# Expert rows of each sequence's first tile gathered during its routing, and the gather slots of the second attention dealt out anew

### Which function is being tuned?

```python
def peer(h, w_query, sub_keys_1, sub_keys_2, expert_u, expert_v):
    ...
    def chunk(xc):                                   # 128 tokens
        q = (xc @ w_query).reshape(TOK_CHUNK, PEER_HEADS, 2, PEER_HALF)
        s1 = jnp.einsum('thd,hkd->thk', q[:, :, 0], sub_keys_1, ...)
        s2 = jnp.einsum('thd,hkd->thk', q[:, :, 1], sub_keys_2, ...)
        v1, i1 = lax.top_k(s1, PEER_TOPK)
        v2, i2 = lax.top_k(s2, PEER_TOPK)
        cand = (v1[..., :, None] + v2[..., None, :]).reshape(TOK_CHUNK, PEER_HEADS, PEER_TOPK * PEER_TOPK)
        vals, ids = lax.top_k(cand, PEER_TOPK)
        ...
        experts = e1 * N_KEYS + e2
        g = jax.nn.softmax(vals, axis=-1)
        u = jnp.take(expert_u, experts, axis=0)
        vv = jnp.take(expert_v, experts, axis=0)
        a = jax.nn.gelu(jnp.einsum('td,thkd->thk', xc, u), approximate=False) * g
        return jnp.einsum('thk,thkd->td', a.astype(vv.dtype), vv)

def encoder(x, c, ...):                              # called for x_prompt, then for x_sample
    h = rms_norm(x, g_norm_mix[l]) * (1.0 + scale1) + shift1
    mix = token_mixers(h, l, ...)                    # differential attention, dilated attention, gates, w_out
    x = x + (gate1 * mix).astype(x.dtype)
    h = rms_norm(x, g_norm_ffn[l]) * (1.0 + scale2) + shift2
    ff = peer(h, w_query[l], sub_keys_1[l], sub_keys_2[l], expert_u[l], expert_v[l])
    x = x + (gate2 * ff).astype(x.dtype)
    return rms_norm(x, g_final)
```

### Which lines change?

The first tile of each sequence (tiles 0 and 4) is gathered during the routing of its own sequence. VectorE writes the experts and shares of that tile straight into their buffers in SBUF, head by head, and GpSimd waits for `listed`, one count for each head. Routing has 32 slots, 4 a head: the first 6 hold the last groups of the sequence before (nothing, in sequence 0), the next 26 the first groups of the own tile, and its last 6 groups (`rest`) follow behind routing. The v rows of tiles 0 and 4 are summed on TensorE. Beside `attend(1)` up to routing there are 90 groups of tiles 1 to 3 in place of 112, dealt out anew: 3 for a head of differential attention in place of 4, 10 for a pair of dilated attention in place of 11, and so on. `gather_alone` has three tiles. TensorE's query products of a head are issued one head ahead in routing, and the first unit of the next attention head is scored within the last units of the head before. The next sequence's first norm moves behind routing.

```diff
+class RouteHooks:
+    def __init__(self, before, own, s):
+        self.before, self.own, self.tile = Hooks(before if s else None), Hooks(own), NT * s
+    def of_slot(self, i, b, k):
+        if isinstance(i, int) and i == 0:
+            if 4 * b + k < OVER:
+                return self.before, 0, GPT - OVER + 4 * b + k, self.tile - 1
+            return self.own, 0, 4 * b + k - OVER, self.tile
+        return self.own, 4 * i + 2 * b - OVER // 2, k, self.tile
...
+    def rest(self):
+        for n in range(GPT - OVER, GPT):
+            self.own.front(0, n, self.tile)
+            self.own.back(0, n, self.tile)
+        self.own.end(self.tile)
...
-    at = {0: (0, 2, 4, 6, 7), 1: (0, 1, 1), 2: (0, 1, 1)}[g]
-    before = 11 * pair + (0, 5, 8)[g]
+    at = {0: (0, 2, 4, 6), 1: (0, 1, 1), 2: (0, 1, 1)}[g]
+    before = 10 * pair + (0, 4, 7)[g]
...
-DIL_HOOKS = 11 * PAIRS - GPT
+OVER = 6
+DIFF_HOOKS = 3 * HEADS
+MERGE_HOOKS = DIFF_HOOKS + 10 * PAIRS - 2 * GPT
+GATE_HOOKS = MERGE_HOOKS + PAIRS
+OUT_HOOKS = GATE_HOOKS + 3 * C // 2
+POST_HOOKS = OUT_HOOKS + C - 2
+assert POST_HOOKS + 4 == GPT - OVER
...
+def head_pairs(eng, tallies, per_turn, last=True):
+    yield 0
+    with turns(eng, HEADS // 2 - (1 if last else 2), tallies, per_turn) as i:
+        yield i + 1
+    if not last:
+        yield HEADS // 2 - 1
...
+        def sum_banks(tile):
+            return (O, XV) if tile % NT == 0 else ((O, PV), (S[0], S[1]))[tile % 2]
...
 GpSimd:
-                    pool.wait_ge(record_out[j], 16 * HEADS * (s + 1))
-                tile_loads(NT * s)
+                tile = NT * s
+                pool.dma_start(h2_tile[:, tile % 2, :], h2_d[tile]).then_inc(tile_in[tile % 2], 16)
+                pool.wait_ge(listed, HEADS * s + 1)
+                gather_u(tile, 0, 0)
...
+                with pool.Fori(1, HEADS - 1) as head:
+                    for r in range(3):
+                        gather_u(tile, head, r + 1)
+                        gather_v(tile, head, r)
+                    pool.wait_ge(listed, head + (HEADS * s + 2))
+                    gather_u(tile, head, 4)
+                    gather_v(tile, head, 3)
...
 TensorE, routing:
+                hook = RouteHooks(None, gather(NT * s), s)
+                query(0, 0)
+                query(0, 1)
+                key_scores(0, 0)
+                key_scores(0, 1)
+                for i in head_pairs(pe, t, {**IN4, PA: 2, XA: 2, S[0]: 2, S[1]: 2}, last=False):
+                    for b in range(2):
+                        final = isinstance(i, int) and 2 * i + b == HEADS - 1
+                        for j in range(2):
+                            if not final:
+                                query(1 - b, j)
+                            hook.back_from_begin(i, b, j)
+                            if not final:
+                                key_scores(1 - b, j)
+                        for k in range(2, 4):
+                            hook.back_from_begin(i, b, k)
...
 VectorE, differential attention:
+                        elif not last:
+                            dve.wait_ge(z_in[1 - j], turn * 16 + s * Z_PER_SEQ)
+                            unit_max(0, 1 - j)
...
-                        if tile < NT - 1:
-                            hook.front(h * (NT // 2), tile, 0)
-                        if tile == NT - 1:
-                            hook.front(h * (NT // 2), tile, 0)
-                        hook.back(h * (NT // 2), tile, 0)
+                        if tile < NT - 1:
+                            hook.front(*hook.of_head(turn, j, tile), 1)
+                        if tile < NT - 1:
+                            hook.back(*hook.of_head(turn, j, tile), 1)
...
 VectorE, routing:
-                for i in rounds(bool(hooks), dve, HEADS // 2, t,
-                                {S[0]: 2, S[1]: 2, "rec": 2, "step": 48}):
+                beside_route = RouteHooks(beside, alone(NT * s), s)
+                for i in head_pairs(dve, t, {S[0]: 2, S[1]: 2, "rec": 2, "step": 48}):
                     for b in range(2):
                         for j in range(2):
-                            hook.front(i * 2, 16 + 2 * b + j, 3)
-                            hook.back(i * 2, 16 + 2 * b + j, 3)
+                            beside_route.front(i, b, j)
+                            beside_route.back(i, b, j)
...
+                        beside_route.front(i, b, 2)
+                        beside_route.back(i, b, 2)
...
+                        beside_route.front(i, b, 3)
+                        beside_route.back(i, b, 3)
...
+                        dve.tensor_copy(experts[:, 0, ds((2 * i + b) * K16, K16)], expert_f[:, 0:K16])\
+                            .then_inc(listed, 1)
...
+                        dve.tensor_scalar(shares[:, 0, ds((2 * i + b) * K16, K16)], gexp[:, 0:K16], grec[:, 0:1],
+                                          None, ALU.mult)
...
-            gather_alone(dve, alone, t, {"step": 4, **EVERY_SUM})
+            gather_alone(dve, alone)
```

More of the change, by code:

```diff
@@ L121, in key_tiles, with rounds @@
     return range(max(tile - 1, 0), min(tile + 2, NT))
[L124 to L129, removed]
+def rounds(written_out, eng, count, tallies, per_turn):
+    if written_out:
+        yield from range(count)
+    else:
+        with turns(eng, count, tallies, per_turn) as i:
+            yield i
+def head_pairs(eng, tallies, per_turn, last=True):
[4 more added lines that the diff above has]
+        yield HEADS // 2 - 1
 def heads_of_attention(eng, tallies, per_turn, head):
@@ L157, in front @@
             last = isinstance(group, int) and group == GPT - 1
-            pair = (NT * self.seq + tile) * GPT // 2 + base + k // 2
-            self.gather[1]((NT * self.seq + tile) * GPT + group, pair, group, k % 2, tile % 2, last)
+            pair = tile * GPT // 2 + base + k // 2
+            self.gather[1](tile * GPT + group, pair, group, k % 2, tile % 2, last)
     def back(self, base, k, tile):
@@ L163, in back, with end, of_head @@
             group = 2 * base + k
-            pair = (NT * self.seq + tile) * GPT // 2 + base + k // 2
-            self.gather[2]((NT * self.seq + tile) * GPT + group, pair, group, k % 2, tile % 2)
+            pair = tile * GPT // 2 + base + k // 2
+            self.gather[2](tile * GPT + group, pair, group, k % 2, tile % 2)
+    def end(self, tile):
+        if self.gather:
+            self.gather[3](tile, tile // NT, tile % NT, tile % 2)
+    @staticmethod
+    def of_head(turn, j, k):
+        return (3 * turn - 5, k + 1) if j else (3 * turn - 3, k)
     def front_on(self, n, tile):
@@ L379, in build, with summed_on_pe @@
         BANKS = [PA, XA, PV, XV, *S, O, VB]
-        SUMS = ((O, PV), (S[0], S[1]))
-        EVERY_SUM = {bank: 1 for pair in SUMS for bank in pair}
+        def sum_banks(tile):
+            return (O, XV) if tile % NT == 0 else ((O, PV), (S[0], S[1]))[tile % 2]
+        TILE_IN = [sum(16 if n % NT == 0 else 48 for n in range(tile % 2, tile + 1, 2)) for tile in range(SEQS * NT)]
+        def summed_on_pe(tile, n):
+            return n - (NT - 1) * GPT * (tile // NT)
         consts_in = sem("consts_in")
@@ L423, in build @@
         record_out = [sem(f"record_out{j}") for j in range(2)]
+        listed = sem("listed")
         tile_in = [sem(f"tile_in{j}") for j in range(2)]
@@ L693, in gather_front, with gather_back_of, gather_back @@
                 pass
[L695 to L703, removed]
+            def gather_back_of(tile):
+                def gather_back(n, pair, group, p, b):
+                    for k in range(GS):
+                        j = p * GS + k
+                        pe.wait_ge(vdiag_ready, summed_on_pe(tile, n) * GS + k + 2)
+                        pe.wait_ge(v_in[j], (pair + 1) * 16)
+                        for half, bank in enumerate(sum_banks(tile)):
+                            mm = pe.matmul(bank[:, :], vdiag[:, k, :], vrows[:, j, half * F:(half + 1) * F],
+                                           start=False, stop=False, skip_group_check=True)
+                        mm.then_inc(v_read[j], 1)
+                return gather_back
             def gather_end(tile, s, row, b):
-                for bank in SUMS[b]:
+                for bank in sum_banks(tile):
                     pe.matmul(bank[:, :], zeros[:, :], gfin[:, 0:F], start=False, stop=True,
@@ L954, in attend, with query, key_scores @@
                             used[bank].up()
+                hook = RouteHooks(None, gather(NT * s), s)
+                def query(b, j):
+                    bank = (PA, XA)[j]
+                    chunk_landed(2 * b + j)
+                    pe.wait_ge(bank.emptied, used[bank].n)
+                    product(bank, lambda c: w[:, 2 * b + j, c * P:(c + 1) * P], lambda c: hT[:, c, :], C,
+                            first=(j == 0))
+                def key_scores(b, j):
+                    pe.wait_ge((PA, XA)[j].emptied, used[(PA, XA)[j]].n)
+                    pe.wait_ge(S[j].emptied, used[S[j]].n)
```

(51 more changed lines are left out.)

252 lines of the change are left out of this document (138 added, 114 removed).

### What did one profiled run look like?

How to read it: one execution, slowest core, us unless ns; L and a number is a source line. 1 busy time by engine, 2 the same in 40 slices (tenths; PEclk the granted TensorE clock), 3 DMA queues, 4 the chain that set the end, 5 groups by cost and what they waited for, 6 DMA issues and landing times.

```text
span 4996.7 us, 37990 instructions
## 1 busy us (share of the span) xinstructions
PE 3496.4 (70%) x9014; PEld 1620.9 (32%) x9014; DVE 2886.6 (58%) x6434; ACT 1022.6 (20%) x2280; POOL 2670.9 (53%) x2857
## 2 busy tenths in 40 slices
PE   8999998976576677767379525325667776767676
PEld 2445553433233333333224212212222222222222
DVE  1342113028889998888888889994444444344433
ACT  1343231010033333333111011101111111111111
POOL 0000000000077767888878885327777777777776
PEclk9999998998787777877679757667888888888888
DMA  7222221231298889999989997539999999999998
GB/s 258 58 57 57 60 60 43 67 115 39 60 343 313 312 302 320 347 348 357 316 309 364 364 342 254 190 125 325 337 340 344 335 338 347 336 339 336 348 332 306
DMA packets 475547, 1267.42 MB, mean 254 GB/s; under 512 B 56729, under 2 KB 186169, under 8 KB 473121
## 3 DMA queue, kind: packets, MB, share of 16 engines
q0 software_dynamic: 298016, 1084.36, 59.6%
q1 hardware_dynamic: 175680, 176.51, 11.4%
q10 hardware_dynamic: 1728, 5.24, 0.3%
HBM read 1251.11 MB, written 14.84 MB: 253 GB/s over the span
## 4 chain that ended last, share of the span: by engine, by line
POOL 35%; issue 24%; DVE 22%; PE 15%; DMA 2%; ACT 2%; POOLq 1%; DVEq 0%; SPq 0%; ACTq 0%
POOL vrows L627 18%; POOL urows L615 12%; DVE vsum L1345 5%; PE bank_pv L680 4%; PE bank_pa L680 4%; DVE urows L1306 3%; POOL pad_p L594 2%; POOL experts_now L608 2%; PE bank_xv L680 1%; PE bank_xa L680 1%; DVE region L1510 1%; DMA vrows<-in_expert_v,experts_now 1%; DVE region L1682 1%; DVE region L1694 1%; DVE region L1684 1%
## 5 line engine op out<-in xcount | busy, mean ns | idle before, releaser
L1306 DVE CUSTOM_DVE_ANT_0 urows<-urows,h_tile 128x1024 f32<-128x1024 f32 x1024 | 1238.7, 1225 | 961.3 <-DMA urows<-in_expert_u,experts_now 943.7
L627 POOL DMA_INDIRECT vrows<-in_expert_v,experts_now x1024 | 1220.4, 1192 | 273.1 <-issue 239.7
L615 POOL DMA_INDIRECT urows<-in_expert_u,experts_now x1024 | 1100.3, 1074 | 319.1 <-issue 318.4
L680 PE MATMUL bank_pa<-hT,w 128*128 128x512 f32 x1792 | 853.2, 632 | 206.5 <-DMA w<-in_w_query 138.8
L603 POOL DMA_DIRECT2D experts_tile<-experts x8 | 5.0, 630 | 1422.7 <-DMA shares<-share 1422.7
L701 PE MATMUL bank_s<-vrows,vdiag 128*128 128x512 f32 x1024 | 554.9, 704 | 236.7 <-DMA vrows<-in_expert_v,experts_now 214.8
L1345 DVE SCALAR_TENSOR_TENSOR vsum<-vrows,weights,vsum 128x1024 f32<-128x1024 f32 x512 | 658.8, 1287 | 80.7 <-DMA vrows<-in_expert_v,experts_now 67.7
L680 PEld LDWEIGHTS bank_pa<-hT,w 128*128 128x128 f32 x1792 | 358.2, 204 | 670.7 <-issue 596.7
L701 PE MATMUL bank_o<-vrows,vdiag 128*128 128x512 f32 x512 | 322.6, 717 | 311.2 <-DMA vrows<-in_expert_v,experts_now 300.1
L701 PEld LDWEIGHTS bank_s<-vrows,vdiag 128*128 128x128 f32 x1024 | 226.1, 227 | 565.5 <-issue 432.0
L1035 ACT ACTIVATE vdiag<-ident,weights 128x128 f32<-128x128 f32 x512 | 166.5, 391 | 1152.7 <-DVE weights L1323 1113.9
(11 more groups left out here) (255 smaller groups left out, 3628.9 us busy)
## 6 DMA issues: line engine op xcount, KB each, us to landing
w<-in_w_heads SPq DMA_DIRECT2D x120, 512.0 KB, 6.7
w<-in_w_merge SPq DMA_DIRECT2D x48, 512.0 KB, 4.0
w<-in_w_query SPq DMA_DIRECT2D x32, 576.0 KB, 4.9
urows<-in_expert_u,experts_now POOLq DMA_INDIRECT x1024, 6.1
vrows<-in_expert_v,experts_now POOLq DMA_INDIRECT x1024, 6.3
urows<-in_w_ada SPq DMA_DIRECT2D x8, 1536.0 KB, 7.7
vrows<-in_w_ada SPq DMA_DIRECT2D x8, 1536.0 KB, 8.6
w<-in_w_out SPq DMA_DIRECT2D x16, 512.0 KB, 6.8
```

The lines of the kernel that those rows point to most:

```text
L615: pool.indirect_dma_start(out=urows[:, h * GS + k, :], out_offset=None, in_=ins["expert_u"], in_offset=bass.IndirectOffsetOnAxis(ap=now[:, ...
L627: pool.indirect_dma_start(out=vrows[:, h * GS + k, :], out_offset=None, in_=ins["expert_v"], in_offset=bass.IndirectOffsetOnAxis(ap=now[:, ...
L680: mm = pe.matmul(out, lhsT(c), rhs(c), start=(c == 0), stop=(c == n - 1))
L1306: dve.tensor_tensor_reduce(urows[:, j, :], urows[:, j, :], h2_tile[:, b, :], 1.0, 0.0, ALU.mult, ALU.add, dots[:, p, k:k + 1]).then_inc(u_ ...
```

### What were the times without the change?

| | before |
|---|---|
| median of 3 runs | 4993.8 us |
| the profiled execution, device time | 4998.55 us |
| its span in the profile | 4996.7 us |
| PE busy | 3496.4 us (70%) |
| DVE busy | 2886.6 us (58%) |
| ACT busy | 1022.6 us (20%) |
| POOL busy | 2670.9 us (53%) |
| moved by DMA | 1267.42 MB, mean 254 GB/s |
| granted TensorE clock, mean | 0.833 |

### What happened to the run time?

Change in run time: -4.2%.

The changed kernel took 4785.2 us, the median of four runs (4783.3 to 4786.2), against 4994.8 us: the ratio is 0.958, with a 95% interval of 0.9565 to 0.9602. The profiled execution spans 4780.9 us, 215.8 us less than before.

What follows compares the result with a forecast made beforehand. The prediction took the kernel from 1360 us on to be bound by its gathers, with two stretches of idle DMA engines to fill: 4994 - 175 - 120 + 15, about 4715 us, with a range of 4645 to 4795 us.

Steps and rivals of the forecast that it cites:

- The first hole: Sequence 0's routing, DMA engines idle: gathers start about 205 us earlier, VectorE sets the pace at 0.85 of DMA rate, 175 us gained.
- The second hole: Sequence 1's routing, DMA engines 0.57 busy: 16 groups more for some 50 us more, about 150 us, cut to 120 us.
- Beside attention 22 groups are gone, and VectorE and the DMA engines fall in the same proportion: Beside attention: 22 groups fewer lower VectorE (83% busy) and DMA load alike; each group counted at about 12.4 us of transfers.
- Run-on units give little there: Beside attention: scoring the next head's first unit within the head before gives little; no size was put on it.
- Tile 0's sums leave VectorE, TensorE has room: Tile 0's gathers: moving its sums to TensorE takes 128 x 1.29 = 165 us off VectorE, and TensorE has room.
- The 15 us that the prediction took off its gain for serial tails: Behind routing: serial tails were put at 15 us, added to the forecast time.
- The way to a slower kernel: Both routings: fixed slots make VectorE, TensorE and GpSimd wait, 8 us in each of 64 slots, 5030 us; slower: 0.03.

### Why was the prediction right, and which step was mis-sized?

The prediction of 4715 us, in a range of 4645 to 4795 us, held the measured 4785 us, and the direction and the main mechanism, idle DMA engines filled with gathers, were right. The gain was put at 279 us and came out at 210 us, and that it stayed in the range is in part luck: one term was about 82 us too high, and others that were too low made up for some of it (the end of the kernel, by 38 us).

The main cause of the outcome is that two stretches in which the DMA engines stood idle are now filled with gathers, while the bytes are the same. Most of the kernel's second part is set by 1074 MB of gathered rows, at 337 to 350 GB/s in its long stretches. In the routing of sequence 0 the DMA engines were 0.14 busy and are now 0.93 to 0.98, and in that of sequence 1 they were 0.57 and are now 0.95 (3200 to 3500 us). With sequence 0's first tile gathered behind its routing, all else kept, the kernel took 4965.5 us in place of 4785.2 us; with sequence 1's first tile behind its routing it took 4951.2 us. The Trainium skill, page Perfetto Trace Analysis, section Optimization Strategy, says that where a kernel has several regimes, each with its own most-contended engine, interleaving them may help. This trace agrees: in the kernel before, sequence 0's routing had VectorE 0.89 busy beside DMA engines at 0.14, and the gathers alone had VectorE 0.41 busy beside DMA engines at 0.93.

Point by point:

- **The first hole, gathers some 205 us earlier in sequence 0, was put at 175 us.** The first head was listed at 1174 us in place of the expected 1155 us, and 32 groups cost 251 us there in place of 406 us at the price of the gathers alone: 156 us. Part of the late start is not the gathers' doing: with the tile gathered behind its routing the first head was listed just as late, 48 us after the start of routing against 32 us before; which part of the new order does that, no run tested. The prediction had VectorE setting the pace at 0.85 of the DMA rate, though its own 322 us of transfers in 350 us make 0.92. VectorE was 0.87 busy there and the DMA engines about 0.96, and from 1200 to 1500 us VectorE's largest wait was for u rows, 23 us in 26 waits: the transfers set the pace, at 51.5 us for a head of four groups. The size was nearly right.
- **The second hole, in sequence 1's routing, was put at 120 us and gave 115 us, partly by luck.** The prediction had 16 groups more for 50 us more; it was 88 us more (463.9 us against 375.6 us). That would be 38 us off, but for the 28 us that it took off for engines near their limits, and the group's price of 12.7 us for 12.4 us. VectorE was to set the pace; from 3200 to 3500 us it was 0.84 busy and the DMA engines 0.95.
- **"Beside attention 22 groups are gone, and VectorE and the DMA engines fall in the same proportion" is the step that was mis-sized.** It put the saving at the full price of 22 groups, 279 us at 12.7 us each; the stretches fell by 198 us, so about 82 us were missing, more than the whole error of the sum. Its row for attention, DMA engines 0.97 and VectorE 0.83 busy, lies in dilated attention. Differential attention, which held 32 of the groups, read 0.88 and 0.92 before: there VectorE's work and its waits set the time of a head, and no wait of VectorE was for a transfer. So its 8 groups gave back 49 us, 6.2 us for each, in place of 102 us. A head with three groups took 53.5 us, one with four 60.7 us: VectorE's 10.1 us of a group were saved, and its idle time rose from 5.1 to 8.1 us a head. The fixed slots leave VectorE waiting between the last group of one head and the first of the next, up to 3.3 us for TensorE's scores and 3.7 us for ScalarE's root, and GpSimd, which is at most two groups ahead, stopped gathering there: the DMA share fell from 0.88 to 0.77.

  That a slot costs less there, a run shows: with four groups a head put back and eight fewer in the dilated stretch, and nothing else changed, the kernel took 4751.8 us, 33 us less, and differential attention grew by 49 us for its 8 groups while the dilated stretch, 0.96 busy on the DMA engines, fell by 86 us.

  In the changed kernel itself the dilated stretch gave up 4 groups and fell by 69 us, more than the 51 us of their price. The merge, gates, projection and norm gave up 10 groups and fell by 79 us in place of 127 us. There VectorE's largest waits were for transfers before (43 us in all) and are for TensorE's products now (58 us in two places), and between 2700 and 2900 us TensorE is 0.96 busy at a granted clock of 0.98: TensorE seems to bound this stretch now, but no run changed it to test that.
- **"Run-on units give little there" was right.** With the run-on undone the kernel took 4787.6 us, the same. It shortens the differential attention of sequence 1 by 8 us and lengthens the work ahead of sequence 0's routing by 12 us, where a head took 36.8 us in place of 35.0 us.
- **"Tile 0's sums leave VectorE, TensorE has room" was right and matters.** With these sums on VectorE the kernel took 4881.3 us: a head of routing 0 went from 51.5 to about 68 us, with VectorE up to 0.97 busy. So about 96 of the 210 us hang on moving the sums (112 us, if each kernel is compared with the kernel before beside it). As TensorE was 0.79 to 0.91 busy there with them, at a granted clock of 0.93 to 0.96, the room was not large.
- **The 15 us that the prediction took off its gain for serial tails were not seen.** The end even fell by 23 us more than its 26 groups are worth, about the 24 us that the kernel before lost between its last list and its first group of sequence 1.
- **The way to a slower kernel, 8 us of waits for each of 64 slots, did not come.** After the first, a head of routing took 49 to 54 us against 50 us for its four groups of transfers at 12.4 us each, at most 5 us for four slots. The price was also added up wrongly: 64 times 8 us are 512 us, which on top of 4715 us make 5227 us; 5030 us would need some 5 us a slot.

Behind the sum stands the rate of the transfers. The Trainium skill, page DMA: Bandwidth & Descriptors, section Where 436 GB/s comes from, has HBM reads into SBUF bound near 358 GB/s for a core. These traces agree in size: stretches of 300 us and more with the DMA engines 0.95 to 0.97 busy moved 342 to 350 GB/s, though single windows of 100 us and more read slightly above it (363 GB/s from 1200 to 1300 us of the changed kernel). The estimates here were worked out with the measured rates.

### What carries over to other kernels?

Where a kernel has a stretch bound by transfers and one bound by an engine with the transfers idle, start the transfers as soon as the first part of their list exists, and check that the engine of that stretch has the time for what goes with them: here the sums had to go to TensorE for half of the gain. A group of work taken out of a stretch saves the transfers' price only if the transfers set the pace there, so take the row from that very stretch; in a stretch of fixed slots with waits, read from its trace what a slot costs (here 6.2 us in one stretch and 10.8 us in the next), and put the work where its waits already are.

### What did the runs show of the hardware that was not expected?

TensorE's granted clock rose with the work put into routing. In sequence 1's routing it was a mean of 0.65 with TensorE 0.45 busy before, and 0.92 with it 0.85 busy after. In sequence 0's routing it was 0.84 with no gathers beside it (TensorE 0.64 busy), 0.93 to 0.96 with the sums on TensorE (0.79 to 0.91 busy), and 0.65 with the gathers beside it and the sums on VectorE (0.29 to 0.32 busy). These are means of the two levels, 1.2 and 2.4 GHz. So the sums cost TensorE less there than in the gathers alone, where the granted clock was 0.85: from 1180 to 1500 us the products for the sums took a mean of 622 and 606 ns, and from 3600 us on those of the same shape took 681 to 722 ns. The rows of the first, and two of the three of the second:

```profile
L801 PE MATMUL bank_o<-vrows,vdiag 128*128 128x512 f32 x192 | 103.5, 622 | 12.9 <-ACT vdiag L1155 7.2 <-DMA vrows<-in_expert_v,experts_now 5.7
L801 PE MATMUL bank_xv<-vrows,vdiag 128*128 128x512 f32 x192 | 100.6, 606 | 0.0
...
L801 PE MATMUL bank_s<-vrows,vdiag 128*128 128x512 f32 x1017 | 554.2, 707 | 214.3 <-DMA vrows<-in_expert_v,experts_now 203.3 <-ACT vdiag L1155 11.1
L801 PE MATMUL bank_o<-vrows,vdiag 128*128 128x512 f32 x256 | 162.6, 722 | 119.0 <-DMA vrows<-in_expert_v,experts_now 107.8 <-ACT vdiag L1155 11.1
```
